# Squares of a pair of chunks added on GpSimd ahead of the sum on TensorE, in a hybrid decoder layer on eight cores

## The diff under test

For every norm but those of the halo, the memory, the first tile of x and the last tile of the final norm, a new step "pre" stands one slot behind the squares: GpSimd adds the second chunk's squares onto the first's, in place and in bf16. TensorE then sums one chunk (four matmuls of one column) instead of two (eight), after waiting for that step. For x and h1 the sums and the root stand one slot further back than before; for N2, H2 and F they stand where they stood.

```diff
--- before.py
+++ after.py
@@ -189,6 +189,10 @@
     return {"XH": 1, "NH": 1, "MEM": 2}.get(nk[0], 4)
 
 
+def paired(nk):
+    return nk[0] not in ("XH", "NH", "MEM") and nk[:2] != ("X", 0) and nk[:2] != ("F", 3)
+
+
 def root_of(ck):
 
     if ck[0] == "FN":
@@ -216,9 +220,12 @@
 
     def sums(nk, sq, ss, root):
         for q in range(parts(nk)):
+            late = 1 if nk[0] in ("X", "H1") and paired(nk) else 0
             put(sq[q], "sq", nk, q)
-            put(ss[q], "ss", nk, q)
-        put(root, "root", nk)
+            if paired(nk):
+                put(sq[q] + 1, "pre", nk, q)
+            put(ss[q] + late, "ss", nk, q)
+        put(root + late, "root", nk)
 
     def scaled(ck, slots):
         for q, k in enumerate(slots):
@@ -734,9 +741,9 @@
             key = ("ss", nk, q)
             b = open_bank(key, "x")
             t = sq_dst(nk, q)
-            for s in seen.need(("sq", nk, q), ("ones",)):
-                e.wait_ge(*s)
-            n = t.shape[1]
+            for s in seen.need(("pre", nk, q) if paired(nk) else ("sq", nk, q), ("ones",)):
+                e.wait_ge(*s)
+            n = 1 if paired(nk) else t.shape[1]
             for blk in range(blocks(nk)):
                 for i in range(n):
                     m = e.matmul(ps[:, b, blk:blk + 1], lhsT=t[:, i, blk * 128:(blk + 1) * 128], rhs=ones[:, 0:1],
@@ -1663,13 +1670,21 @@
             e.tensor_tensor(out=t[:, 1, 0:n], in0=f[:, 2, 0:n], in1=t[:, 0, 0:n], op=ALU.subtract).then_inc(
                 *pool_norm.tick(("halves", key)))
 
+        def presum(nk, q):
+            t = sq_dst(nk, q)
+            for s in seen.need(("sq", nk, q)):
+                e.wait_ge(*s)
+            e.tensor_tensor(out=t[:, 0, :], in0=t[:, 0, :], in1=t[:, 1, :], op=ALU.add).then_inc(*pool_norm.tick(("pre", nk, q)))
+
         loads = tile_loads()
         for k in range(NS):
             while loads and loads[0][0] < k:
                 load(*loads.pop(0)[2:])
             for step in steps[k]:
                 kind, a = step[0], step[1:]
-                if kind == "masks":
+                if kind == "pre":
+                    presum(*a)
+                elif kind == "masks":
                     e.dma_start(out=maskb[:, :, :], in_=masks_d.ap()).then_inc(*s_const[3].tick(("masks",)))
                     e.dma_start(out=sinks[:, 0, :], in_=sinks_d.ap()).then_inc(*s_const[1].tick(("sinks_in",)))
                 elif kind == "root":
```

## What the kernel has to compute

```python
def rms_norm(x, gain):
    xf = x.astype(jnp.float32)
    y = xf * lax.rsqrt(jnp.mean(xf * xf, axis=-1, keepdims=True) + RMS_EPS)
    return (y * gain.astype(jnp.float32)).astype(x.dtype)

h = h + 0.5 * swiglu(rms_norm(h, g_ffn1), w_ffn1_in, w_ffn1_out)
u = rms_norm(h, g_mix)                       # attention and convolution of u follow
h = h + mixed @ w_mix_out
h = h + memory_cross_attention(rms_norm(h, g_xattn), rms_norm(mem, g_mem), w_xq, w_xkv, w_xo)
h = h + 0.5 * swiglu(rms_norm(h, g_ffn2), w_ffn2_in, w_ffn2_out)
out = rms_norm(h, g_final)
```

## The kernel as it stood

| | before |
|---|---|
| median of 3 runs | 2725.38 us (2725.06 to 2726.68) |
| the profiled execution, its time | 2724.5 us |
| its span (slowest core) | 2723.0 us |
| spans of the 8 cores | 2713.7 to 2723.0 us |
| TensorE matmul busy | 2638.7 us, 97% |
| VectorE busy | 1543.0 us, 57% |
| ScalarE busy | 801.4 us, 29% |
| GpSimd busy | 354.0 us, 13% (699 instructions) |
| granted TensorE clock, share of full speed | 0.993 to 0.995 |
| chain of waits that ended last | PE 92%, DVE 3%, DMA 2%, issue 2% |
| VectorE product of 128x512 in f32 (line 1245) | 688 ns each, 352 times |

### One profiled run, no edit

One profiled execution on the slowest core, in us unless ns is written; L12 is line 12 of the kernel. 1 busy time (PEld: TensorE's weight loads), 2 busy tenths in 40 slices (PEclk: granted clock), 3 DMA queues, 4 the chain that ended last, 5 costly groups with the idle time before them and its releaser, 6 DMA issues.

```text
span 2723.0 us, 46426 instructions; the slowest of 8 cores (2713.7 to 2723.0 us)
## 1 busy us (share of the span) xinstructions
PE 2638.7 (97%) x15594; PEld 1310.3 (48%) x15594; DVE 1543.0 (57%) x3250; ACT 801.4 (29%) x1782; POOL 354.0 (13%) x699
## 2 busy tenths in 40 slices
PE   6999999999999999999999999999999999999997
PEld 3554444454455445544544455445544544454443
DVE  4643466456744774566447645774576656555334
ACT  2223233232332333233322223333232422332011
POOL 2111111111111011111111111111101110111000
PEclk9999999999999999999999999999999999999999
DMA  8888897567976858887489647693865795446542
GB/s 178 131 159 144 184 184 165 110 134 162 186 173 143 154 109 194 168 184 141 105 178 222 125 100 162 156 232 90 166 119 121 207 214 119 84 107 151 124 84 83
DMA packets 159477, 405.21 MB, mean 149 GB/s; under 512 B 13840, under 2 KB 19600, under 8 KB 159248
## 3 DMA queue, kind: packets, MB, share of 16 engines
q0 software_dynamic: 68288, 235.14, 49.7%
q1 hardware_dynamic: 90960, 167.11, 20.2%
HBM read 548.05 MB, written 55.71 MB: 222 GB/s over the span
## 4 chain that ended last, share of the span: by engine, by line
PE 92%; DVE 3%; DMA 2%; issue 2%; ACT 0%; POOL 0%; DVEq 0%; SPq 0%; POOLq 0%; ACTq 0%
PE ps L687 42%; PE ps L679 41%; PE ps L945 4%; PE ps L742 1%; DVE uF L1289 1%; DMA vo<-stage 1%; PE ps L883 1%; DMA xst<-h 1%; PE ps L920 1%; PE ps L755 1%; PE ps L909 1%; PE ps L897 1%; DVE hF L1301 1%; DMA hF<-x 0%; PE ps L813 0%
## 5 line engine op out<-in xcount | busy, mean ns | idle before, releaser
L687 PE MATMUL ps<-uF,wt 128*128 128x512 bf16 x5632 | 1291.1, 380 | 20.2 <-DVE sg L1235 8.4
L687 PEld LDWEIGHTS ps<-uF,wt 128*128 128x128 bf16 x5632 | 540.3, 98 | 651.2 <-issue 41.4
L679 PE MATMUL ps<-act,wt 128*128 128x512 bf16 x2816 | 634.2, 380 | 0.1
L1044 ACT ACTIVATE sg<-ps 128x512 f32<-128x512 f32 (+1 forms) x374 | 216.4, 579 | 966.1 <-PE ps L687 878.8
L679 PEld LDWEIGHTS ps<-act,wt 128*128 128x128 bf16 x2816 | 270.1, 98 | 312.1 <-issue 4.6
L1235 DVE SCALAR_TENSOR_TENSOR sg<-sg,ps 128x512 f32<-128x512 f32 (+1 forms) x374 | 247.2, 661 | 238.4 <-ACT sg L1044 237.2
L1261 DVE SCALAR_TENSOR_TENSOR hF<-ps,hF 128x512 f32<-128x512 f32 x256 | 176.7, 691 | 289.2 <-PE ps L679 271.8
L1245 DVE TENSOR_TENSOR act<-sg,ps 128x512 bf16<-128x512 f32 x352 | 242.1, 688 | 133.6 <-PE ps L687 115.9
L679 PE MATMUL ps<-uM,wt 128*128 128x512 bf16 x1024 | 245.0, 382 | 15.0 <-DVE mx L1580 11.1
L1654 POOL DMA_DIRECT2D wt<-w_ffn_in x176 | 96.3, 552 | 681.6 <-PE ps L679 271.9
L679 PEld LDWEIGHTS ps<-uM,wt 128*128 128x128 bf16 x1024 | 95.7, 98 | 136.3 <-issue 31.8
(11 more groups left out here) (179 smaller groups left out, 2140.2 us busy)
## 6 DMA issues: line engine op xcount, KB each, us to landing
wt<-w_ffn_in POOLq DMA_DIRECT2D x176, 512.0 KB, 9.9
wt<-w_ffn_out POOLq DMA_DIRECT2D x64, 512.0 KB, 7.5
xst<-h SPq DMA_DIRECT2D x56, 512.0 KB, 16.0
xst<-x SPq DMA_DIRECT2D x48, 512.0 KB, 8.5
hF<-x SPq DMA_DIRECT2D x32, 512.0 KB, 19.9
wt<-w_cx POOLq DMA_DIRECT2D x32, 512.0 KB, 10.8
h<-hF SPq DMA_DIRECT2D x16, 1024.0 KB, 14.2
wt<-w_mo POOLq DMA_DIRECT2D x32, 512.0 KB, 9.0
```

The lines of the kernel that those rows point to most:

```text
L679: m = e.matmul(out, lhsT=a, rhs=b, start=i == 0, stop=i == len(pairs) - 1)
L687: m = e.matmul(out, lhsT=a, rhs=b, start=i == 0, stop=i == len(pairs) - 1)
L1044: e.activation(out=t[:, 0:n], in_=ps[:, B.of(unit), 0:n], func=AF.Tanh, scale=0.5).then_inc(*act_gate.tick(("sg", unit)))
```

## Expected

The prediction took the kernel to be bound by TensorE, busy 97% of the span. 2725.4 - 13.0 (matmuls gone) + 3.0 (two losses of 1.5) = 2715.4 us, 8 times in 10 between 2710 and 2724.

## Measured

Run time stayed within half a per cent, up by 0.45%.

The change made the kernel slower. Beside the kernel before, the ratio of the times was 1.0045, 95% interval 1.003 to 1.006; on 2725.4 us that is about 12 us, or 2737.7 us. The same pair timed again later gave 1.0029 (1.0018 to 1.0041), 2734.4 us against 2725.9 us. The forecast was 2715.4 us, a gain. Some executions had one or both dies slowed down; they are left out of all times and ratios given here.

What follows compares the result with a forecast made beforehand.

Steps and rivals of the forecast that it cites:

- what leaves TensorE leaves the span: Sums of 144 pairs, in the chain of waits on TensorE: 576 matmuls with their weight loads go, 13.0 us less.
- The price of one addition: GpSimd's 128x512 addition: two to three times VectorE's 0.69 us, 1.4 to 2.1 us, some 250 us in all.
- The room between square and sum: Between hM's first square and its sum at 524.64 us: 8.4 us free where the addition needs about 2.
- VectorE disturbed by GpSimd: In the mixing stages: shares a 1.5 us loss with sums in short slots whose addition stands behind weight loads and roots.
- The strongest way to the other side: Additions caught behind loads, or slower VectorE, hold TensorE 0.15 us at each of 144 pairs: 21.6 us, time 2734 us.
- The root of the first h1 half: First h1 half spreads its root one slot after the sum instead of two: 1.5 us loss.

## Afterwards

### Why the prediction was wrong

**The main cause.** The gain was real and was lost twice over. Halving TensorE's sums alone made the kernel faster (ratio 0.9965); with the shift, 0.9945, about 15 us. GpSimd's additions then cost 12 us because TensorE and ScalarE wait for them, and another 12 us through their running beside the rest, for the most part because VectorE is held up while they run. A kernel with steps as long as the additions but without their traffic, and one with the traffic but without the waits, ran at 0.9989 and 0.9999; both together, in the change, at 1.0045 and 1.0029.

**That what leaves TensorE leaves the span: right.** The prediction took 13.0 us off for 576 matmuls at 0.022 us. In the chain of waits eight one-column matmuls in 0.18 us became four in 0.08 us, and the halving alone measured 9.8 us by the mean span (10.9 us over all executions), with 13 us inside the interval of the ratio.

**The price of one addition: too high, and of no help.** It was estimated at 1.4 to 2.1 us; the trace has 1.16 us (median), 170.5 us in all. The error that made the sign wrong was not in how long GpSimd works but in what else stands still then.

**The room between square and sum: the first failing step.** The prediction read 8.4 us between a square and its sum at one calm place and let it stand for 144 pairs, with 1.5 us for all exceptions, sharing that sum with VectorE. The reading was right there, but on core 1 of the kernel before 18 of the 144 pairs had less than 2 us between the end of the square and the first weight load of the sum. Among the norms whose sums stayed where they stood, the room was smallest where the sums of two norms coincide. Before the change, on core 1 (start us, us, instruction):

```profile
2459.02 1.06 ACT L1057 ACTIVATE sqn<-hM 128x1024 bf16<-128x1024 f32 x1 [1.52 <-PE ps L742]
...
2461.35 0.34 PE L742 MATMUL ps<-ones,sqn 128*128 128x1 bf16 x8
```

This square ends at 2460.08 and its sum starts 1.27 us later, hardly more than an addition lasts. From the timeline of the changed kernel, core 1, where the final norm of one tile meets h2 of the last half (start us, us, instruction, idle before it and releaser):

```profile
2480.50 1.06 ACT L1064 ACTIVATE sqn<-hM 128x1024 bf16<-128x1024 f32 x1 [1.42 <-PE ps L749]
...
2481.46 1.04 ACT L1064 ACTIVATE sqn<-hF 128x1024 bf16<-128x1024 f32 x1
2481.69 1.03 POOL L1651 TENSOR_TENSOR sm<-sm,mhalf 128x4 f32<-128x4 f32 x1
...
2483.34 1.15 POOL L1677 TENSOR_TENSOR sqn<-sqn 128x512 bf16<-128x512 bf16 x1
2484.43 1.72 POOL L1661 DMA_DIRECT2D wt<-w_ffn_in  x3
...
2484.63 0.24 PE L749 MATMUL ps<-ones,sqn 128*128 128x1 bf16 x4 [1.45 <-POOL sqn L1677]
...
2484.97 1.06 ACT L1064 ACTIVATE sqn<-hM 128x1024 bf16<-128x1024 f32 x1 [2.47 <-PE ps L749]
...
2486.14 2.30 POOL L1677 TENSOR_TENSOR sqn<-sqn 128x512 bf16<-128x512 bf16 x2
...
2487.48 0.24 PE L749 MATMUL ps<-ones,sqn 128*128 128x1 bf16 x4 [0.73 <-POOL sqn L1677]
```

The square of hM is done at 2481.56, but GpSimd works in program order and first finishes a root; its addition starts at 2483.34, and TensorE waits 1.45 us. The buffers of squares are two, and the square of hF fills the other, so ScalarE's next square of hM waits 2.47 us for that sum. The next additions, of hF and then of this hM, begin at 2486.14, after three weight loads, and TensorE stands again for 0.73 us. Square, addition, sum and next square have become one serial loop over three engines. Between 2455 and 2491 us on the scale of the kernel before, every core fell back by 3.6 to 3.7 us; with the waits alone it was 3.9 to 5.2 us, with the traffic alone 1.7 to 1.9 us. In the whole span TensorE waited 12.1 us for additions in 12 places, and with the waits kept and the traffic taken away the kernel was 11.8 us slower than without GpSimd's step: about eight times the 1.5 us that the prediction allowed.

**VectorE disturbed by GpSimd: the second failing step.** It was named and got a share of 1.5 us, with no row behind it. A kernel with additions for which TensorE never waits lost 12.0 us; in it TensorE waited 8.0 us more for VectorE and 2.6 us more for GpSimd's roots, so most of the loss, not all, goes by VectorE. In the change VectorE's busy time rose from 1543.0 to 1576.1 us over the same instructions. On core 1, 35 instructions were held until an addition ended (a copy of two columns took 1.24 us instead of 0.17, a multiply-add of 512 columns 3.45 us instead of 0.75). All of them have all operands in SBUF; with an operand in PSUM none was held (352 products of 128x512: 689 ns, longest 691). VectorE is only 58% busy, but it frees the PSUM banks, in program order, and so one held instruction stops TensorE: 2.89 us at one place, where the kernel without additions waits 0.19 us, with a fall of the granted clock to 0.50 behind it.

The Trainium skill has this in "SBUF — State Buffer", section "Who interferes with whom": a VectorE instruction with two SBUF inputs, or a copy or tensor_scalar in a two-port mode, contends with GpSimd for a shared port pair, and the one that comes second "fully blocks". The traces agree that instructions with two SBUF inputs and copies are held, by up to 2.70 us, that those with a PSUM operand are not, and that where VectorE's instruction was ahead the addition took longer instead, up to 1.72 us. They differ in one point: GpSimd's power on 128x5, which reads two tiles in SBUF for 1.19 us, held no VectorE instruction by more than 0.11 us, and here the measurement decides.

**The strongest way to the other side** was drawn as 0.15 us at each of 144 pairs, 21.6 us. The total was near (24 us) and the picture was wrong, so the nearness is luck: at most pairs nothing was lost, and TensorE waited for an addition at 12 places, 0.3 to 2.4 us each. The way to a slower kernel was drawn as needing a loss at all 144, and slower had a chance of 0.09.

**The root of the first h1 half**, spread one slot behind its sum instead of two, was given 1.5 us, because TensorE "already waits 12.2 us for such roots". That row was read too widely: of its 5 waits 4 lie in the first 53 us and in the last norm, at norms that the change leaves alone, and one, 4.0 us at 334.5 us, is at h1. At that place the waits went from 3.0 to 2.6 us (mean of eight cores), and the shift as a whole was no cost: without it the changed kernel was 19.9 us slower. What the prediction took for a small loss was what kept the change near even.

### What to carry to other kernels

- Work put on GpSimd is not free because GpSimd is idle. Before moving it, look at which VectorE instructions will run beside it: here those with all operands in SBUF could stand until it ended. Watch the longest duration of a group, not the mean or the median, which hide 35 cases among 3250.
- Slack between producer and consumer must be read at the tightest place, where two streams share a ring of buffers or a queue, and not at a typical one. A step put between them lengthens the time that a buffer is held, and with two buffers that soon closes a loop.
- To divide a loss, build the wait without the traffic and the traffic without the wait: two kernels gave 11.8 and 12.0 us, and their sum met the change within 1.4 to 2.9 us. Then look for what else each of them moves: the traffic alone also made the roots late.

### What the runs showed of the hardware that was not expected

- A power on a 128x5 tile in f32 keeps GpSimd for 1.19 us, as long as an addition of 128x512 in bf16 (1.16 us), and holds VectorE up by no more than 0.11 us. So GpSimd's being busy is not enough to block VectorE; whether the size of the operands or the operation decides was not tried.
- The blocking goes across a gap: the multiply-add of 3.45 us stood through one addition, the issue of a weight load of 0.57 us and a second addition. Other instructions whose record starts 0.30 us ahead of the addition (behind the issue of a weight load) were held as well, with 2.03 us instead of 0.75. Others with a head start kept their time, as the pair at 686.23 us did. Why the head start did not save the first was not tried.
- The additions suffer too: they take 1.14 us at the shortest and 1.72 us at the longest, where a VectorE instruction with all operands in SBUF was ahead of them.
